# Value tiles in the inversion's late steps, and six idle matmuls among them

## The chip, the cores and the metric

The kernel runs on the 8 cores of one Trainium2 chip. Each core computes 64 of the 512 output rows (tokens) and needs nothing from the other cores. The metric is the device time of the slowest core, in microseconds (us). Cores 0 to 3 lie on one die, 4 to 7 on the other.

## The reference

One layer of a hybrid decoder, for 512 tokens of width 1024 in float32:

```python
xn = rms_norm(h, norm1_w)
p = xn @ w_in                       # one projection for both mixers and both gates
y_a = rwkv7_branch(p_rw, ...)       # delta rule: state' = state*w + (state . -kk) (kk*a) + v k, 8 heads of 64
y_b = mla_branch(q_down, kv_down, k_pe_raw, ...)   # low-rank q and kv, QK norm, rotary key, causal softmax
mixed = sigmoid(g_a) * y_a + sigmoid(g_b) * y_b
h = h + mixed @ w_out
h = h + peer_ffn(rms_norm(h, norm2_w), ...)        # top 16 of 128*128 experts for each of 8 heads
```

The MLA branch needs, of the same 512 tokens, keys `K = rms_norm(kvd @ w_ukv[:, :512])` and values `V = kvd @ w_ukv[:, 512:]`. The RWKV branch is computed in chunks of 64 tokens; its delta rule needs for each chunk and head the inverse of a 64 by 64 unit triangular matrix.

## The kernel before

The program is written engine by engine, with semaphores between them; each engine runs its instructions in the order in which they are written. The stages are: the input projection (to about 104 us), the pair products of the chunks (to 132 us), **the inversion** (132 to 199 us), the scan over 8 chunks (199 to 241 us), the tail with the output projection (to 260 us), then the queries and top-16 searches of PEER, and from 282 us to the end the gathers of expert rows from memory.

The change is in the inversion. It has 22 steps, `n` = 0 to 21, of the same shape on three engines. There are 32 matrices of 64 by 64 for the two halves of the array, in four groups; five levels double the solved block size. In step `n`:

- TensorE (PE) makes `first_product(n)` for n up to 19 (A times the current inverse, 32 matmuls of 64 by 64 on line 618), then `second_product(n - 2)` for n from 2 on (32 more on line 618, or on line 598 in the last four), then whatever `beside_inverse(n)` lists.
- ScalarE (ACT) copies the first product out of PSUM (line 1141). It may do so for step n only when the second product of step n is done, since that one still reads the buffer; and the first product of step n + 1 needs this copy. Then it moves one half of a transposed block to its side (line 1077), and does its own `beside_inverse(n)`.
- VectorE (DVE) adds the second product to the inverse (line 1427, in the last four line 1434), transposes it (lines 1194 and 1195), and does its own `beside_inverse(n)`. The next second product needs that addition.

`beside_inverse` holds the work of the MLA branch: `v_tile` (line 746, one tile of 128 tokens of V: two matmuls of 512 columns), `k_pair` (line 686, two heads of K, also two matmuls of 512 columns), `q_up` (701), `qpe_up` (710), `k_sums` (693), `q_sums` (715, 719), `k_columns` (728), `qpe_swap` (733). On VectorE these are reciprocals of norms (1397, 1404, 1411), the scaling of K (1401) and of q (1407, 1412), and the rotary turn of q (1416 to 1418). On ScalarE they are the copies of V (1112), of K and its squares (1116, 1117), of q (1120, 1121, 1124, 1125) and square roots (1128, 1131, 1133).

A float32 matmul of the program shows as two MATMUL records in the trace: a value tile, two matmuls, is "x4".

SyncE (SP) issues the weight loads in a written order, each behind waits on the engines that free the memory: gate weights `w_gate[0..7]` (1 MB each, line 377), `w_uq` (394, 400), `mla_w_o` (422), `rw_w_o` (426), `w_out` (430), then the PEER query weights (434). POOL makes the level masks (1564), a few small constants (1570 to 1575), and later issues the gathers (1850).

Of the kernel before, what the change touches and what calls it, by code (L numbers as in the profile page):

```python
# [143 lines left out]
def phase_trunk(nc, k, io):  # L144
# [146 lines left out]
    with nc.Block() as block:  # L291
# [40 lines left out]
        mla_dve, MLA_DVE = k.sem("mla_dve"), in_order("down_inverse qd0 qd1 qd2 kvd0 kvd1 kpe_normed kpe q qpe_normed qpe")  # L332
# [5 lines left out]
        def _(sp):  # L338
# [55 lines left out]
            sp.dma_start(w_uqn, io["w_uq_nope"]).then_inc(up_ld, 16)  # L394
            sp.wait_ge(mla_dve, MLA_DVE["kpe"])
            for i in range(1, PAIRS):
                sp.dma_start(kpe[QUARTER[i]], kpe[rope]).then_inc(kpe_spread, 16)
            sp.wait_ge(RV_done, GR)
            sp.wait_ge(x_done, 1)
            sp.dma_start(w_uqp, io["w_uq_pe"]).then_inc(up_ld, 16)  # L400
# [5 lines left out]
            sp.wait_ge(k_done, PAIRS)  # L406
            sp.wait_ge(v_done, TT)
            paced_gate_load(4, 15)
            sp.wait_ge(x_done, 18)
# [41 lines left out]
        def _(pe):  # L451
# [226 lines left out]
            def k_pair(j):  # L678
                if j == 0:
                    pe.wait_ge(V_done, GR)  # L680
                    pe.wait_ge(Vt_out, GR)
# [7 lines left out]
            def k_sums():  # L689
                pe.wait_ge(k_out, PAIRS)  # L690
                pe.wait_ge(v_out, TT - 1)
# [4 lines left out]
            def q_up():  # L696
                pe.wait_ge(v_out, TT)
# [37 lines left out]
            def v_tile(t):  # L735

                if t == 0:
                    pe.wait_ge(ukv_ld, 32)
                    pe.wait_ge(mla_dve, MLA_DVE["kvd1"])
                    pe.wait_ge(KV_out, GR)  # L740
                elif t == 1:
                    pe.wait_ge(mla_dve, MLA_DVE["kpe"])
                else:
                    pe.wait_ge(v_out, t - 1)
                for f in range(KVT):
                    last = pe.matmul(ps[:, 6 + t % 2], kvd[:, f, t * P:(t + 1) * P], w_ukv[:, f, HEADS * NOPE:], start=f == 0, stop=f == KVT - 1)
                last.then_inc(v_done, 1)

            def beside_inverse(n):
                for t in {0: (0, 1), 2: (2,), 3: (3,)}.get(n, ()):  # L750
                    v_tile(t)
                if n in (1, 2, 4, 5):
                    k_pair((1, 2, 4, 5).index(n))
                if n == 8:
                    k_sums()
                if n == 6:
                    q_up()
                if n == 7:
                    qpe_up()
                if n == 10:  # L760
# [1242 lines left out]
```

## Time and profile before

| | |
|---|---|
| median of 3 runs | 494.32 us (493.67 to 495.14) |
| the profiled execution | 495.06 us; its slowest core, 2, has a span of 493.3 us |
| spans of the cores | 484.3 us (core 1) to 493.3 us (core 2) |
| mean granted TensorE clock | 0.784 to 0.810 of full |
| busy share of the span, core 2 | PE 75%, DVE 61%, ACT 30%, POOL 26% |

All times below are microseconds from the first instruction of core 2. The clock column of a stretch is TensorE's granted clock as a share of its full 2.4 GHz; 0.50 is the lower of its two levels, 1.2 GHz. The scan's first product, on line 878, is the first work behind the inversion.

### The profile page before, as it was taken

Reading aid. Unit: us, or ns where it says so; the run is one execution under the profiler, and the core shown is the slowest. Engines: PE = TensorE matmul, PEld = TensorE weight load, DVE = VectorE, ACT = ScalarE, POOL = GpSimd, SP = SyncE. Lnnn points to the kernel's source line nnn. Section 1 sums busy time; section 2 is a strip of 40 time slices with the busy share of each in tenths; the row PEclk is TensorE's granted clock in tenths of the full one; section 3 lists DMA queues with packets and bytes.
Section 4 is the critical chain, followed back from the end, with each engine's and each line's share of the span. In section 5 each row is a group of like instructions: output and inputs, shape, how many; then the busy total and the mean of one; then the engine's idle time right before and its main releaser. Section 6 shows DMA issues by size and latency. Waiting matters only on the chain. (4 is left out here: it accounts for less than half of the span.)

```text
span 493.3 us, 9263 instructions; the slowest of 8 cores (484.3 to 493.3 us)
## 1 busy us (share of the span) xinstructions
PE 369.1 (75%) x3766; PEld 168.9 (34%) x3766; DVE 303.1 (61%) x663; ACT 150.0 (30%) x331; POOL 126.5 (26%) x135
## 2 busy tenths in 40 slices
PE   6898979898899678899987763195666666666654
PEld 2445433477547557455443422020111111111101
DVE  3597968966824785765521799995444344444444
ACT  4369794525537744212201212110000000000000
POOL 2850000002496000000000167077444343430000
PEclk9899999998999956999997995588555555555568
DMA  7816232213333333587999489999999999999994
GB/s 214 275 43 202 100 129 85 86 44 90 107 95 90 88 89 88 134 198 218 329 344 337 171 266 316 343 337 341 342 342 341 312 347 339 332 351 339 341 305 177
DMA packets 20842, 111.30 MB, mean 226 GB/s; under 512 B 2624, under 2 KB 3008, under 8 KB 10688
## 3 DMA queue, kind: packets, MB, share of 16 engines
q0 software_dynamic: 9504, 67.11, 40.2%
q1 hardware_dynamic: 10880, 43.37, 29.2%
q8 instruction: 30, 0.49, 0.4%
q10 hardware_dynamic: 416, 0.23, 0.3%
q14 instruction: 12, 0.10, 0.1%
HBM read 110.24 MB, written 0.26 MB: 224 GB/s over the span
## 5 line engine op out<-in xcount | busy, mean ns | idle before, releaser
L1688 PE MATMUL ps<-arena 128*64 128x512 f32 x256 | 110.9, 967 | 76.2 <-DVE arena L1819 75.5
L1826 DVE CUSTOM_DVE_ANT_0 arena<-arena 128x1024 f32<-128x1024 f32 x64 | 78.4, 1225 | 79.2 <-DMA arena<-in_peer_uv_dram,arena 79.0
L1850 POOL DMA_INDIRECT arena<-in_peer_uv_dram,arena x62 | 72.9, 1175 | 201.5 <-DVE arena L1775 125.9
L1688 PEld LDWEIGHTS ps<-arena 128*64 128x64 f32 x256 | 20.3, 190 | 167.5 <-issue 167.5
L1728 ACT ACTIVATE arena<-arena 128x1 f32<-128x1 f32 x64 | 13.0, 203 | 161.1 <-DVE arena L1826 159.9
L477 PE MATMUL ps<-arena 128*128 128x65 f16 (+2 forms) x408 | 50.1, 281 | 5.2 <-DVE arena L1201 5.2
L1564 POOL TENSOR_TENSOR arena<-arena,consts 128x512 f32<-128x512 f32 x20 | 25.7, 1315 | 91.2 <-PE ps L526 74.7
L477 PEld LDWEIGHTS ps<-arena 128*128 128x128 f16 (+1 forms) x408 | 25.7, 98 | 32.1 <-issue 7.9
L618 PE MATMUL ps<-arena 64*64 64x64 f32 x1152 | 27.4, 251 | 8.5 <-DVE arena L1427 6.0
L618 PEld LDWEIGHTS ps<-arena 64*64 64x64 f32 x1152 | 23.9, 160 | 19.5 <-issue 11.5
L1201 DVE SCALAR_TENSOR_TENSOR arena<-arena 128x1024 f16<-128x1024 f32 (+1 forms) x18 | 21.9, 1219 | 10.1 <-ACT arena L959 10.0
L495 PE MATMUL ps<-arena 128*128 128x512 f32 x48 | 23.0, 624 | 3.3 <-DVE arena L1212 2.0
L1427 DVE TENSOR_TENSOR arena<-ps,arena 128x512 f32<-128x512 f32 x16 | 10.9, 683 | 22.0 <-PE ps L618 21.9
L1141 ACT ACTIVATE arena<-ps 128x512 f32<-128x512 f32 x20 | 11.9, 597 | 29.0 <-PE ps L618 25.7
L1819 DVE TENSOR_SCALAR arena<-consts,arena 128x64 f32<-128x64 f32 x64 | 19.9, 311 | 0.0
L1077 ACT ACTIVATE arena<-arena 64x256 f32<-64x256 f32 x40 | 16.6, 415 | 3.9 <-DVE arena L1366 3.2
L959 ACT ACTIVATE arena<-arena 128x1024 f16<-128x1024 f32 (+1 forms) x18 | 17.5, 973 | 0.0
L819 PE MATMUL ps<-arena 128*64 128x512 f32 x64 | 16.8, 613 | 0.0
L1632 PE MATMUL ps<-arena 128*64 128x512 f32 x64 | 16.5, 662 | 0.0
L495 PEld LDWEIGHTS ps<-arena 128*128 128x128 f32 x48 | 9.1, 201 | 15.7 <-issue 9.2
L598 PE MATMUL ps<-arena 64*64 64x64 f32 x256 | 10.5, 232 | 2.8 <-DVE arena L1474 2.6
L607 PE MATMUL ps<-arena 64*64 64x64 f32 x400 | 9.9, 230 | 2.5 <-DVE arena L1347 0.9
(330 smaller groups left out, 537.0 us busy)
## 6 DMA issues: line engine op xcount, KB each, us to landing
arena<-in_w_in_dram SPq DMA_DIRECT2D x18, 512.0 KB, 4.4
arena<-in_w_gate_dram SPq DMA_DIRECT2D x16, 512.0 KB, 5.0
arena<-in_w_q_dram SPq DMA_DIRECT2D x8, 1024.0 KB, 24.6
arena<-in_w_out_dram SPq DMA_DIRECT2D x8, 512.0 KB, 13.9
arena<-in_xT_dram SPq DMA_DIRECT2D x4, 512.0 KB, 8.2
arena<-in_mla_w_o_dram SPq DMA_DIRECT2D x4, 512.0 KB
arena<-in_rw_w_o_dram SPq DMA_DIRECT2D x4, 512.0 KB
arena<-in_peer_uv_dram,arena POOLq DMA_INDIRECT x66, 47.4
```

The lines of the kernel that those rows point to most:

```text
L477: last = pe.matmul(ps[0:m, bank_of(name), 0:cols.stop - cols.start], w[:, part_of(name), f, 0:m], xs[:, f, cols], start=f == 0 and w is w_ ...
L495: last = pe.matmul(ps[:, bank_of(TILES[n])], ring[n % NRAW][:, f], xw[:, f], start=f == 0, stop=f == KT - 1)
L618: last = pe.matmul(ps[out, bank_ + b, i * C:(i + 1) * C], stationary[rows, s_at + q], moving[rows, m_at + q], start=True, stop=True)
L819: last = pe.matmul(ps[HALF[b], 6 + side], xo[:, f], w_gate[f][:, at_:at_ + T], start=f == 0, stop=f == KT - 1)
L959: act.activation(w_hi[:, part_of(name), :, 0:tile_m(name)], tile_raw(name), ACT.Copy, scale=SCALE).then_inc(w_hi_ready, 1)
L1077: last = act.activation(sides(TmT, g, 1)[HALF[e]], src[HALF[1 - e]], ACT.Copy)
L1201: dve.scalar_tensor_tensor(w_lo[:, part_of(name), :, 0:m], tile_raw(name), SCALE, w_hi[:, part_of(name), :, 0:m], ALU.mult, ALU.subtract). ...
L1564: pool.tensor_tensor(group(dst, g), group(AabT, g), level_mask(f"level{level}_t", slice(0, P), GP), ALU.mult).then_inc(level_ready, 1)
L1688: last = pe.matmul(ps[HALF[b], 5 + b], weights[:, j % 4], rows[s][:, D + b * T:D + (b + 1) * T], start=False, stop=j == PICKS - 1)
L1819: dve.tensor_scalar(weights[:, j % 4], fold, acts[:, j:j + 1], gates[:, j:j + 1], ALU.mult, ALU.mult).then_inc(weight_ready, 1)
L1826: dve.tensor_tensor_reduce(junk, rows[s][:, 0:D], xrep, 1.0, 0.0, ALU.mult, ALU.add, dots[:, j:j + 1]).then_inc(dot_done, 1)
L1850: pool.indirect_dma_start(rows[s], None, io["peer_uv"], bass.IndirectOffsetOnAxis(ap=index[:, j:j + 1], axis=0)).then_inc(row_ld[s], 16)
```

## The change

Four things are moved or added, and the memory banks, semaphores and loads that go with them.

1. The four value tiles leave steps 0 (two), 2 and 3 and go to steps 12, 15, 17 and 19. All use bank 5. ScalarE's copies follow in steps 13, 16, 18 and 20.
2. What was behind them moves forward: `k_pair` from steps 1, 2, 4, 5 to 0, 1, 2, 4; `q_up` from 6 to 3; `qpe_up` from 7 and `k_sums` from 8 to 6; `q_sums` from 10 to 8; `k_columns` from 12, 15 to 11, 14; `qpe_swap` from 17 to 16.
3. New: `keep_busy`, one float32 matmul of a 128 by 128 identity with 512 columns of a constant table, into a bank that nobody reads. It stands in steps 9, 10, 13, 18, 20 and 21.
4. On VectorE the four reciprocals of 128 columns for K go one by one into steps 7, 8, 9, 10; the reciprocal for q is cut into two halves at steps 11 and 14, and its scaling goes to step 17; the work on the rotary part goes from 14 to 10 and from 19 to 18; K's scaling from 13, 14, 16, 17 to 12, 13, 15, 16.

SyncE: the load of `w_uq_pe` follows that of `w_uq_nope` at once; gate row 4, whose memory the value weights use, is loaded when the scan starts, ahead of rows 5 to 7, each now one scan product later; the four loads of `mla_w_o` also wait for one scan product more.

```diff
@@ SyncE
-            sp.wait_ge(x_done, 1)
             sp.dma_start(w_uqp, io["w_uq_pe"]).then_inc(up_ld, 16)
...
-            paced_gate_load(4, 15)
-            sp.wait_ge(x_done, 18)
+            sp.wait_ge(x_done, 17)
...
-            for f in range(5, KT):
-                sp.wait_ge(sa_done, f - 4)
+            for f in range(4, KT):
+                sp.wait_ge(sa_done, f - 3)
                 gate_load(f)
             sp.dma_start(k.x_own, io["x_own"]).then_inc(up_ld, 16)
             for j in range(RT):
-                sp.wait_ge(sa_done, j // 2 + 4)
+                sp.wait_ge(sa_done, j // 2 + 5)
@@ TensorE
             def v_tile(t):
                 if t == 0:
-                    pe.wait_ge(ukv_ld, 32)
-                    pe.wait_ge(mla_dve, MLA_DVE["kvd1"])
-                    pe.wait_ge(KV_out, GR)
-                elif t == 1:
-                    pe.wait_ge(mla_dve, MLA_DVE["kpe"])
+                    pe.wait_ge(mla_act, MLA_ACT["qpe_sd"])
                 else:
-                    pe.wait_ge(v_out, t - 1)
+                    pe.wait_ge(v_out, t)
...
+            def keep_busy(bank_, cols):
+
+                pe.matmul(ps[:, bank_, 0:cols], ident, k.const("chunk_start")[:, 0:cols], start=True, stop=True)
+
             def beside_inverse(n):
-                for t in {0: (0, 1), 2: (2,), 3: (3,)}.get(n, ()):
-                    v_tile(t)
-                if n in (1, 2, 4, 5):
-                    k_pair((1, 2, 4, 5).index(n))
...
+                if n in (9, 10):
+                    keep_busy(4, T)
+                if n == 13:
+                    keep_busy(7, T)
+                if n in (18, 20, 21):
+                    pe.wait_ge(k_ready, PAIRS)
+                    keep_busy(4, T)
+                if n in (0, 1, 2, 4):
+                    k_pair((0, 1, 2, 4).index(n))
+                if n == 3:
+                    q_up()
+                if n == 6:
+                    qpe_up()
+                    k_sums()
                 if n == 8:
-                    k_sums()
...
+                if n in (12, 15, 17, 19):
+                    v_tile((12, 15, 17, 19).index(n))
@@ VectorE
-                if n in (9, 10):
+                if n in (7, 8, 9, 10):
                     dve.wait_ge(mla_act, MLA_ACT["k_sd"])
-                    for t in ((0, 1), (2, 3))[n - 9]:
+                    for t in (n - 7,):
...
-                if n == 11:
+                if n in (11, 14):
+                    half = slice(0, 2) if n == 11 else slice(2, PAIRS)
                     dve.wait_ge(mla_act, MLA_ACT["q_sd"])
-                    link(dve.reciprocal(qn_sd[:, :], qn_sd[:, :]))
+                    link(dve.reciprocal(qn_sd[:, half], qn_sd[:, half]))
+                if n == 17:
                     dve.wait_ge(q_zero, 1)
```

How the order stands on TensorE from the last product before the inversion through its first steps. Here 16 matmuls on line 618 (616 after) are one product. Before:

```order
L544 MATMUL ps<-arena,consts 32x512
L618 MATMUL ps<-arena 64x64 x16
L746 MATMUL ps<-arena 128x512 x4
L618 MATMUL ps<-arena 64x64 x16
L686 MATMUL ps<-arena 128x512 x2
L618 MATMUL ps<-arena 64x64 x32
L746 MATMUL ps<-arena 128x512 x2
L686 MATMUL ps<-arena 128x512 x2
L618 MATMUL ps<-arena 64x64 x32
L746 MATMUL ps<-arena 128x512 x2
```

After, with 684 for `k_pair` and 699 for `q_up`:

```order
L542 MATMUL ps<-arena,consts 32x512
L616 MATMUL ps<-arena 64x64 x16
L684 MATMUL ps<-arena 128x512 x2
L616 MATMUL ps<-arena 64x64 x16
L684 MATMUL ps<-arena 128x512 x2
L616 MATMUL ps<-arena 64x64 x32
L684 MATMUL ps<-arena 128x512 x2
L616 MATMUL ps<-arena 64x64 x32
L699 MATMUL ps<-arena 128x64 x12
L616 MATMUL ps<-arena 64x64 x32
```

The value tiles (746) are gone from between the products, and everything behind them has moved up.

TensorE from `q_sums` to the end of the inversion, before:

```order
L715 MATMUL ps<-arena,consts 128x256
L719 MATMUL ps<-arena 128x128
L618 MATMUL ps<-arena 64x64 x64
L728 MATMUL ps<-arena,consts 128x512 x2
L618 MATMUL ps<-arena 64x64 x96
L728 MATMUL ps<-arena,consts 128x512 x2
L618 MATMUL ps<-arena 64x64 x64
L733 MATMUL ps<-arena 128x128
L618 MATMUL ps<-arena 64x64 x16
L598 MATMUL ps<-arena 64x64 x16
L618 MATMUL ps<-arena 64x64 x16
L598 MATMUL ps<-arena 64x64 x48
```

After, from `k_columns` in step 11 on, with 726 for `k_columns`, 740 for a value tile, 745 for an idle matmul and 731 for `qpe_swap`:

```order
L726 MATMUL ps<-arena,consts 128x512 x2
L616 MATMUL ps<-arena 64x64 x32
L740 MATMUL ps<-arena 128x512 x2
L616 MATMUL ps<-arena 64x64 x32
L745 MATMUL ps<-consts 128x512
L616 MATMUL ps<-arena 64x64 x32
L726 MATMUL ps<-arena,consts 128x512 x2
L616 MATMUL ps<-arena 64x64 x32
L740 MATMUL ps<-arena 128x512 x2
L616 MATMUL ps<-arena 64x64 x32
L731 MATMUL ps<-arena 128x128
L616 MATMUL ps<-arena 64x64 x32
```

Where two to three steps in a row held only their 32 matmuls, each step now has something of 512 columns or `qpe_swap` behind them; the last two value tiles and three idle matmuls follow in the same way.

VectorE from the first reciprocal to the reciprocal for q (1404 before, 1410 after), before:

```order
L1397 RECIPROCAL arena<-arena 128x128 x2
L1427 TENSOR_TENSOR arena<-ps,arena 128x512
L1194 STREAM_TRANSPOSE arena<-arena 128x256
L1195 STREAM_TRANSPOSE arena<-arena 128x256
L1397 RECIPROCAL arena<-arena 128x128 x2
L1427 TENSOR_TENSOR arena<-ps,arena 128x512
L1194 STREAM_TRANSPOSE arena<-arena 128x256
L1195 STREAM_TRANSPOSE arena<-arena 128x256
L1404 RECIPROCAL arena<-arena 128x256
L1407 SCALAR_TENSOR_TENSOR arena<-arena,vecs 64x4x64 x2
```

After, the last of the four reciprocals for K's norm and what follows:

```order
L1402 RECIPROCAL arena<-arena 128x128
L1434 TENSOR_TENSOR arena<-ps,arena 128x512
L1199 STREAM_TRANSPOSE arena<-arena 128x256
L1200 STREAM_TRANSPOSE arena<-arena 128x256
L1402 RECIPROCAL arena<-arena 128x128
L1418 RECIPROCAL arena<-arena 128x128
L1419 SCALAR_TENSOR_TENSOR arena<-arena,vecs 128x128
L1434 TENSOR_TENSOR arena<-ps,arena 128x512
L1199 STREAM_TRANSPOSE arena<-arena 128x256
L1200 STREAM_TRANSPOSE arena<-arena 128x256
L1410 RECIPROCAL arena<-arena 128x128
```

One reciprocal stands in a step where two stood; only step 10 has two and a small scaling.

## Rows read from the trace of the kernel before

**Rows 1.** Timeline of POOL: start, duration (us), line, what, [idle before, releaser].
```profile
155.75 0.21 POOL L1575 COPY arena<-consts 32x32 f32<-32x32 f32 x1
...
281.88 1.18 POOL L1850 DMA_INDIRECT arena<-in_peer_uv_dram,arena  x1 [125.92 <-DVE arena L1775]
```
**Rows 2.** Stretches: busy us of PE, PEld, DVE, ACT, POOL; clock; DMA share; GB/s.
```profile
168.00:172.00 4.00, 2.10 (x97) 1.87 (x96) 3.97 (x7) 2.13 (x5) 0.00 (x0) 1.00 0.54 131
172.00:176.00 4.00, 3.40 (x78) 1.87 (x69) 3.92 (x7) 2.22 (x6) 0.00 (x0) 0.75 0.55 135
192.00:196.00 4.00, 3.16 (x102) 3.00 (x96) 1.54 (x3) 1.68 (x4) 0.00 (x0) 0.69 0.24 87
```
**Rows 3.** Timeline of TensorE in the inversion, columns as in rows 1.
```profile
136.77 1.98 PE L746 MATMUL ps<-arena 128*128 128x512 f32 x4 [1.73 <-DVE arena L1391]
...
156.06 2.89 PE L701 MATMUL ps<-arena 128*128 128x64 f32 x24
158.88 1.16 PE L618 MATMUL ps<-arena 64*64 64x64 f32 x64
159.97 0.88 PE L710 MATMUL ps<-arena 128*32 128x64 f32 x48
...
162.84 1.07 PE L693 MATMUL ps<-arena,consts 128*32 128x512 f32 x8
...
195.67 3.09 PE L598 MATMUL ps<-arena 64*64 64x64 f32 x94
198.55 0.27 PE L878 MATMUL ps<-arena 64*64 64x64 f32 x2
```
**Rows 4.** Timeline of ScalarE: copies of steps 0, 4, 5, 8, 9, 12, 14, 15, 16.
```profile
133.81 0.60 ACT L1141 ACTIVATE arena<-ps 128x512 f32<-128x512 f32 x1
...
150.25 0.60 ACT L1141 ACTIVATE arena<-ps 128x512 f32<-128x512 f32 x1
...
153.25 0.60 ACT L1141 ACTIVATE arena<-ps 128x512 f32<-128x512 f32 x1 [0.92 <-PE ps L618]
...
163.02 0.60 ACT L1141 ACTIVATE arena<-ps 128x512 f32<-128x512 f32 x1 [0.70 <-PE ps L618]
...
165.12 0.60 ACT L1141 ACTIVATE arena<-ps 128x512 f32<-128x512 f32 x1 [0.17 <-PE ps L618]
165.74 0.84 ACT L1077 ACTIVATE arena<-arena 64x256 f32<-64x256 f32 x2
166.61 0.69 ACT L1128 ACTIVATE arena<-ps,eps 128x512 f32<-128x512 f32 x1
...
173.59 0.60 ACT L1141 ACTIVATE arena<-ps 128x512 f32<-128x512 f32 x1 [0.78 <-PE ps L618]
...
181.17 0.60 ACT L1141 ACTIVATE arena<-ps 128x512 f32<-128x512 f32 x1 [1.38 <-PE ps L618]
...
184.01 0.60 ACT L1141 ACTIVATE arena<-ps 128x512 f32<-128x512 f32 x1 [1.38 <-PE ps L618]
...
187.94 0.60 ACT L1141 ACTIVATE arena<-ps 128x512 f32<-128x512 f32 x1 [2.47 <-PE ps L618]
```
**Rows 5.** Timeline of VectorE in steps 10 to 14.
```profile
169.01 0.63 DVE L1427 TENSOR_TENSOR arena<-ps,arena 128x512 f32<-128x512 f32 x1
...
170.37 1.73 DVE L1397 RECIPROCAL arena<-arena 128x128 f32<-128x128 f32 x2
...
173.37 1.71 DVE L1404 RECIPROCAL arena<-arena 128x256 f32<-128x256 f32 x1
175.11 0.98 DVE L1407 SCALAR_TENSOR_TENSOR arena<-arena,vecs 64x256 f32<-64x256 f32 x2
...
183.16 0.94 DVE L1411 RECIPROCAL arena<-arena 128x128 f32<-128x128 f32 x1
```
**Rows 6.** Timeline of SyncE's DMA issues, columns as in rows 1.
```profile
218.61 6.95 SPq L422 DMA_DIRECT2D arena<-in_mla_w_o_dram  x4
```
**Rows 7.** One stretch, columns as in rows 2.
```profile
280.00:284.00 4.00, 3.13 (x24) 2.06 (x26) 3.66 (x15) 1.11 (x3) 1.82 (x2) 1.00 0.00 0
```

More of the change, by code:

```diff
@@ L394, in _ @@
             sp.dma_start(w_uqn, io["w_uq_nope"]).then_inc(up_ld, 16)
+            sp.wait_ge(RV_done, GR)
+            sp.dma_start(w_uqp, io["w_uq_pe"]).then_inc(up_ld, 16)
             sp.wait_ge(mla_dve, MLA_DVE["kpe"])
@@ L415, in _ @@
             sp.wait_ge(tt_out, NX + GR)
-            for f in range(5, KT):
-                sp.wait_ge(sa_done, f - 4)
+            sp.wait_ge(k_done, PAIRS)
+            sp.wait_ge(v_done, TT)
+            for f in range(4, KT):
+                sp.wait_ge(sa_done, f - 3)
                 gate_load(f)
@@ L679, in k_pair @@
                 if j == 0:
-                    pe.wait_ge(V_done, GR)
-                    pe.wait_ge(Vt_out, GR)
+                    pe.wait_ge(ukv_ld, 32)
+                    pe.wait_ge(mla_dve, MLA_DVE["kvd1"])
                     pe.wait_ge(RV_out, GR)
@@ L690, in k_sums @@
                 pe.wait_ge(k_out, PAIRS)
-                pe.wait_ge(v_out, TT - 1)
+                pe.wait_ge(KV_out, GR)
                 for j in range(PAIRS):
@@ L696, in q_up @@
             def q_up():
-                pe.wait_ge(v_out, TT)
+                pe.wait_ge(KV_out, GR)
                 pe.wait_ge(up_ld, 32)
@@ L737, in v_tile @@
                 if t == 0:
-                    pe.wait_ge(ukv_ld, 32)
-                    pe.wait_ge(mla_dve, MLA_DVE["kvd1"])
-                    pe.wait_ge(KV_out, GR)
-                elif t == 1:
-                    pe.wait_ge(mla_dve, MLA_DVE["kpe"])
+                    pe.wait_ge(mla_act, MLA_ACT["qpe_sd"])
                 else:
-                    pe.wait_ge(v_out, t - 1)
+                    pe.wait_ge(v_out, t)
                 for f in range(KVT):
-                    last = pe.matmul(ps[:, 6 + t % 2], kvd[:, f, t * P:(t + 1) * P], w_ukv[:, f, HEADS * NOPE:], start=f == 0, stop=f == KVT - 1)
+                    last = pe.matmul(ps[:, 5], kvd[:, f, t * P:(t + 1) * P], w_ukv[:, f, HEADS * NOPE:], start=f == 0, stop=f == KVT - 1)
                 last.then_inc(v_done, 1)
+            def keep_busy(bank_, cols):
+                pe.matmul(ps[:, bank_, 0:cols], ident, k.const("chunk_start")[:, 0:cols], start=True, stop=True)
             def beside_inverse(n):
-                for t in {0: (0, 1), 2: (2,), 3: (3,)}.get(n, ()):
-                    v_tile(t)
-                if n in (1, 2, 4, 5):
-                    k_pair((1, 2, 4, 5).index(n))
-                if n == 8:
-                    k_sums()
[L756 to L760, printed above, removed]
+                if n in (9, 10):
[12 more added lines that the diff above has]
+                    k_sums()
+                if n == 8:
                     q_sums()
-                if n in (12, 15):
-                    k_columns((12, 15).index(n))
-                if n == 17:
+                if n in (11, 14):
+                    k_columns((11, 14).index(n))
+                if n == 16:
                     qpe_swap()
+                if n in (12, 15, 17, 19):
+                    v_tile((12, 15, 17, 19).index(n))
             def first_product(n):
@@ L1109, in beside_inverse @@
             def beside_inverse(n):
-                for t in {1: (0, 1), 3: (2,), 4: (3,)}.get(n, ()):
+                if n in (13, 16, 18, 20):
+                    t = (13, 16, 18, 20).index(n)
                     act.wait_ge(v_done, t + 1)
-                    act.activation(V[:, t], ps[:, 6 + t % 2], ACT.Copy).then_inc(v_out, 1)
-                if n in (2, 3, 5, 6):
-                    j = (2, 3, 5, 6).index(n)
+                    act.activation(V[:, t], ps[:, 5], ACT.Copy).then_inc(v_out, 1)
+                if n in (1, 2, 3, 5):
+                    j = (1, 2, 3, 5).index(n)
                     act.wait_ge(k_done, j + 1)
@@ L1121, in beside_inverse @@
                     act.activation(qn[:, :], own_view(7), ACT.Copy).then_inc(mla_act, 1)
-                if n == 8:
+                if n == 7:
                     act.wait_ge(mla_pe, MLA_PE["qpe_up"])
@@ L1408, in beside_inverse @@
                     last.then_inc(mla_dve, 1)
-                if n == 14:
+                if n == 10:
                     dve.wait_ge(mla_act, MLA_ACT["qpe_sd"])
```

19 lines of the change are left out of this document (8 added, 11 removed).

## The prediction

> **What bounds the kernel now.** I read the views from the end to the front. The chain that ended last runs through the gathers of expert rows, whose memory traffic fills the last 200 us; the change does not touch them. So the question is when they start. POOL's timeline shows its first gather at 281.88, after 125.92 us in which it waited for VectorE's search alone [rows 1]; at that moment the memory queues are empty (DMA share 0.00 in 280 to 284, [rows 7]). The search hangs on the queries, these on the tail, this on the scan, and the scan on the inversion: its first product stands at 198.55 [rows 3]. Whatever the inversion gains should come out at the end in full, if the loads in between keep up.
>
> The stretches with the clock show what the inversion suffers from [rows 2]. In 168 to 172 TensorE is busy 2.10 of 4 us while VectorE is busy 3.97. In 172 to 176 the granted clock averages 0.75: it has fallen to its lower level of 1.2 GHz. In 192 to 196, with TensorE busy 3.16 of 4, it averages 0.69: it comes back there. About 20 us of the inversion run at half clock.
>
> ScalarE's copy on line 1141 comes once a step, so its starts are the clockwork of the inversion [rows 4]. A step holds 32 matmuls (64 records) of 1.16 us [rows 3] and then a wait for that copy, under which other TensorE work hides:
> - full clock, little else: 163.02 to 165.12, 2.10 us. So about 0.94 us of other work is free, 2.10 - 1.16.
> - full clock with 1.98 us of 512-column work: 150.25 to 153.25, 3.00.
> - half clock, nothing else: 181.17 to 184.01, 2.84. Half clock with `k_columns`: 184.01 to 187.94, 3.93.
>
> VectorE is the other limit. Its addition and two transposes take 169.01 to 170.37, 1.36 us; two reciprocals take 1.73, so one 0.87; the q reciprocal 1.71 (half of it 0.86), its scaling 0.98, the rotary reciprocal 0.94 [rows 5] and its scaling some 0.3, my estimate from a quarter of the columns' work in the rows beside it. Steps 9 to 11 thus cost 3.1 to 4.1 us on VectorE, and this is where TensorE idles and the clock is lost.
>
> **The change, step by step.** I carry the time of ScalarE's copy forward from step 0, at 133.81 [rows 4], at full clock, and take the longest engine in each step.
> - Step 0: `k_pair` (1.98) instead of two value tiles (3.96) with 1.73 of waiting between them [rows 3]. The wait was for the rotated key, needed by the second tile only; now it is first needed by the second product of step 2, after about 138.3, when it has been there since 136.77. Copy 1 at 135.8 (1.98 after copy 0).
> - Steps 1 and 2 with `k_pair`: 3.00 each, 141.8. Step 3 with `q_up` (2.89): 1.16 + 2.89 - 0.14, the overlap that 3.00 shows against 3.14: 3.91, 145.7. Step 4 with `k_pair`: 148.7. Step 5, nothing: 150.8.
> - Step 6: `qpe_up` and `k_sums`, 0.88 + 1.07 = 1.95: 3.0, 153.8.
> - Step 7: TensorE has nothing, but ScalarE has copy, side move, rotary copies and the square root for K: 0.60 + 0.84 + about 0.5 + 0.69 (0.5 is my estimate from the 0.60 of a wider copy) = 2.7, 156.5.
> - Steps 8 and 9: 2.15 and 2.4, where VectorE's 1.36 + 0.87 = 2.23 sets the pace and starts late behind the root: 161.1. Step 10 again 2.15: 163.3. The idle matmuls here (half of 1.98, so 0.99 each) lie beside VectorE and cost nothing.
> - Step 11 inherits VectorE's long step 10: 1.36 + 0.87 + 0.94 + 0.3 = 3.5: copy 12 at 166.8. Before it is at 173.59 [rows 4]. So 6.8 us are in hand at step 12, of which 7.9 are value tiles that still have to be paid.
> - Steps 12, 15, 17 with a value tile: 3.0 each. Steps 13, 14, 16, 18, with an idle matmul, `k_columns` (about 1.05 at full clock, like `k_sums`), `qpe_swap`, an idle matmul: 2.1 each, since these fit into the 0.94 or pass it by 0.1. VectorE needs 1.36 + 0.7 to 1.0 in these steps and keeps up; ScalarE's extra 0.60 for a value copy fits into 2.1 beside 0.60 + 0.84. Sum 9.0 + 8.4 = 17.4: copy 19 at 184.2.
> - The end: value tile 1.98, product 0.58 (half of 1.16), idle 0.99, product 0.58, idle 0.99: 5.1. Scan at 189.3.
>
> Against 198.55 that is 9.2 us earlier. After step 12 the new order needs 22.5 us and the old 198.55 - 173.59 = 25.0, though the new one makes 8 us more of value tiles and 4 us of idle matmuls there: full clock pays for both. What the six idle matmuls cost on the path is 2 x 0.99 at the end and 0.1 in two steps, 2.2 us; those in 9 and 10 lie under VectorE, and the one in 20 might be hidden in part (in the old order the last products took 3.09 us for 94 records [rows 3], more than their work).
>
> I take 0.7 off for small stalls that no row explains, and call the gain 8.5. The profiled execution took 495.06 with a span of 493.3; minus 8.5 is 486.6. The median of the runs lies 0.7 below it, so I forecast 485.8.
>
> Every other edit I cost at nothing. `w_uq_pe` is loaded earlier, which `q_up` in step 3 needs. Without that cover step 3 would wait, at most the 3 us by which 1.2 MB at the 340 GB/s of full traffic would be late. `q_sums` in step 8 (about 156.5) needs a constant that POOL finishes at 155.96 [rows 1]: 0.5 us to spare, and if that is gone a wait of under 1 us.
>
> **The loads behind.** Gate row 4 now loads in the scan, 1 MB or 3 us of full traffic. `mla_w_o`, issued from 218.61 [rows 6], waits for one scan product more, some 5 to 6 us, and holds `rw_w_o` and `w_out` behind it. Everything must have landed before the gathers. In rows 7 the queues are empty from 280 on, against the first gather at 281.88; I read the last weights as landed at about 277. So 4 to 5 us are free, and the shift eats 3 to 5. Bound from below: nothing, my value; from above: 5 us of the gain.
>
> **A rule on the clock that speaks against the change.** First the row: with TensorE busy 3.13 of 4 us the clock is 1.00 [rows 7], and all eight cores run this program side by side. The Trainium skill, page "TensorE: Matmul & The Clock Gate", Part 1, says that once three cores of a die run dense matmuls a current limiter holds the whole die at 13/16 of the clock. By that rule, filling idle time with matmuls on all cores would cost 3/13 of some 50 us of busy time, up to 10 us, and eat the gain. No row here shows such a level, only 1.00, 0.50 and averages across a change; the sum stands without it.
>
> The same page, table at its end, advises against idle gaps between bursts of matmuls as what drops the clock. By that rule the clock would have stayed up before too, in steps of two to three us, and the idle matmuls would be a plain cost of 2.2 us. The trace disagrees: the clock fell behind a stretch with 2.10 of 4 us busy in small pieces [rows 2], so what fills the steps can earn its cost.
>
> **Rivals.**
> - A, the clock falls anyway for a few us. Step 11 is the weak spot: 3.5 us with about 0.58 + 1.05 + 0.58 = 2.2 us of TensorE work, next to 2.10 in the 4 us ahead of the fall [rows 2]. Only cores that meet it badly fall; the value tile of step 12 follows at once, so it should come back soon. Price: two steps at 2.84 instead of 2.10 and a value tile at 3.96 instead of 1.98, 3.5 us. Time 489.3. Chance 0.20.
> - B, slower than before: the clock falls at step 11 or 12 and stays low to the scan, as it did for 20 us. Each half-clock step is its 1.90 (2.84 - 0.94) plus twice its extra work: value tiles 5.9, idle matmuls 3.9, `k_columns` 3.93, swap 2.84: 32.3 for steps 12 to 18, and 9.9 for the end. Scan at 166.8 + 42.2 = 209.0, 10.4 later than before, 504.7. It turns to a loss once about half of these steps run at 1.2 GHz (9.2 of the 19.7 us of difference). For it speaks only that the clock once stayed low; against it, that the low stretch had bare steps and this one has none. Chance 0.08.
> - C, the loads come late: the first gather waits up to 5 us. Time 489 to 490.8. Chance 0.12.
> - D, the change doesn't do what it says: the key or the weights for the first steps are late, or VectorE is behind so far that the reordering gains nothing and the idle matmuls are paid: within 1.5 us of 494.3. Chance 0.07.
>
> **The numbers.** Forecast 485.8 with a chance of 0.53, its own range 483 to 488. The range for 8 in 10 reaches down to 482.5, if the last idle matmuls hide and no stall appears, and up over A and C to 493. I take 0.3%, 1.5 us, for what a measurement of this kernel can tell from no change. Faster by more: the forecast, A, C, a little of D, 0.85. Within: 0.06. Slower: B and a remainder, 0.09.
>
> **What would show it.** In the changed kernel's trace the first product of the scan stands near 189, ScalarE's copies have the distances above, the granted clock is 1.00 in every stretch of 4 us from 133 to 189, and POOL's first gather comes at about 273 with the queues empty before it. I am wrong if the clock falls in the late steps (A, B), if the first gather comes less early than the scan (C), or if the early steps do not shorten.

## The result, and the profile after

The changed kernel takes 491.35 us (median of 20 runs; 489.12 to 502.01), the kernel before 495.2 beside it (20 runs). The ratio is 0.9916, with a 95% interval of 0.9902 to 0.9931: faster by 0.8%, some 4.2 us. The forecast was 485.8, 8.5 us below before. The direction was right, the size was under half. The medians in this document include a few runs in which one die was disturbed, while the ratios leave these out; where the two disagree, the ratio counts. Each ratio is to the kernel before as run beside it: its median was 495.2 us here, 495.25 beside experiments 1 to 4, 495.1 beside 5 to 8 and 496.9 beside 9 to 12.

From the page of the profiled execution (489.9 us): its head, the busy shares, and three rows of its 40 slices of 12.2 us each:

```profile
span 488.1 us, 9287 instructions; the slowest of 8 cores (479.5 to 488.1 us)
...
PE 367.6 (75%) x3778; PEld 164.5 (34%) x3778; DVE 302.3 (62%) x664; ACT 150.3 (31%) x331; POOL 127.6 (26%) x135
...
PE   6899989898898799899887860385666666666655
...
PEclk9999999988899999999997995597555555555557
DMA  7926252113352320778999799999999999999994
```

The clock row is the first to read. The inversion lies in slices 12 to 16, and there it stands at 9: on this core the long stretch at half clock of the kernel before, whose ends [rows 2] show, is gone.

The end of the chain moved with it. POOL's first gather on this core, 5 (start, duration, engine, line, operation, operands, count, idle time before it and its releaser):

```profile
276.73 1.18 POOL L1857 DMA_INDIRECT arena<-in_peer_uv_dram,arena  x1 [121.88 <-DVE arena L1782]
```

It answers to the 281.88 of [rows 1]. To compare eight cores that start at different times, I measure in each from ScalarE's first copy of the inversion ("copy 0", [rows 4]) to the scan's first product. Means over the eight cores, from their traces:

| | before | after |
|---|---|---|
| copy 0 to the scan | 65.4 us (64.7 to 66.0) | 60.25 (57.8 to 62.1) |
| scan to the first gather | 82.5 | 82.0 |
| first gather, from the core's start | 280.3 | 275.15 |
| span | 489.8 | 484.4 |
| lower clock between copy 0 and the scan | 17 to 27 us in every core | 3.4 us in five cores; in core 5 only the last 1.9 us of a stretch that began ahead of copy 0; none in cores 3 and 6 |

So about 5.1 us are won in the inversion, and as much at the gathers: what was won reached the gathers, but less was won than the 9.2 of the sum. And the row has a second message: cores 3 and 6 need 58.0 and 57.8 us, the other six 60.4 to 62.1. TensorE's timeline in step 10 of core 5, one of the six:

```profile
157.65 1.16 PE L616 MATMUL ps<-arena 64*64 64x64 f32 x64
158.75 1.12 PE L745 MATMUL ps<-consts 128*128 128x512 f32 x2
159.80 0.57 PE L616 MATMUL ps<-arena 64*64 64x64 f32 x22
162.53 0.91 PE L616 MATMUL ps<-arena 64*64 64x64 f32 x42 [2.16 <-issue]
163.37 1.13 PE L745 MATMUL ps<-consts 128*128 128x512 f32 x2
```

and the same place in core 3:

```profile
159.68 1.13 PE L745 MATMUL ps<-consts 128*128 128x512 f32 x2
160.73 1.33 PE L616 MATMUL ps<-arena 64*64 64x64 f32 x64
162.00 1.13 PE L745 MATMUL ps<-consts 128*128 128x512 f32 x2
```

Core 5 stops for 2.16 us in the middle of a product, after 22 of its 64 records. No semaphore stands there; "issue" means that it waited for nothing the profile names. Core 0 stops behind the same 22 records for 2.78; over the six cores it is 1.95 to 3.6. The kernel before breaks off at its own 22nd record too, but for 0.29 to 0.84 us in its eight cores. Its core 2:

```profile
160.91 0.57 PE L618 MATMUL ps<-arena 64*64 64x64 f32 x22
162.05 0.85 PE L618 MATMUL ps<-arena 64*64 64x64 f32 x42 [0.57 <-issue]
```

The DMA queues show what it waited for. Core 0 has its gap from 158.55 to 161.33. Its queues in 154 to 158.5 (queue and kind: packets, MB, share of the 16 engines):

```profile
q1 hardware_dynamic: 134, 0.94, 92.2%
```

and in 158.5 to 162:

```profile
q8 instruction: 1, 0.02, 2.3%
q1 hardware_dynamic: 14, 0.01, 1.4%
```

Queue 8 brings the program, one packet of 16 KB every 4 to 5.5 us here where nothing holds it up. The two halves of gate row 2 run back to back from 153.8 to 159.3, no instruction packet starts among them in 154 to 158.5, and the next comes at 158.6, 7.2 us after the last. It takes 1.3 us, and TensorE goes on 1.4 us after its end. The same 1.35 to 1.5 us stand between packet and restart in all six cores, and in all six the packet starts among the last packets of the second half. In cores 3 and 6 it starts at the border between the two halves (at 158.3 and 156.0, each within 0.4 us of it), and TensorE does not stop for over 0.4 us.

How late the packet is shows against kernels with no weight load in these steps (experiments 5 and 9 to 12 below). There, in the cores that pass copy 0 at the full clock, the same packet starts 21.8 to 24.3 us after copy 0. Here the first half starts at 21.3 to 21.8 and the second ends at about 27, and the packet starts at 26.0 to 27.2 in the six cores that stop and at 23.6 and 23.8 in the other two.

In five of the six the clock falls behind the gap. Core 7 in stretches of 4 us (busy time and count for PE, PEld, DVE, ACT, POOL; granted clock; DMA share; GB/s):

```profile
158.00:162.00 4.00, 2.25 (x56) 1.32 (x56) 3.88 (x8) 2.16 (x5) 0.00 (x0) 1.00 0.74 160
162.00:166.00 4.00, 1.88 (x43) 1.76 (x44) 0.28 (x1) 0.23 (x1) 0.00 (x0) 0.75 0.03 4
166.00:170.00 4.00, 4.00 (x88) 1.72 (x91) 3.90 (x8) 2.33 (x6) 0.00 (x0) 0.82 0.52 131
```

VectorE and ScalarE stand still with it in 162 to 166 (0.28 and 0.23 of 4 us): every step hangs on the stopped product.

### The profile page after: what moved, and what is told of

It is laid out like the page before. It is cut to its first block and busy times, and to the rows that moved or that the text cites. A ratio compares the mean times of both kernels' runs of the same rounds, so it can differ in the third digit from the quotient of the medians.

```text
span 488.1 us, 9287 instructions; the slowest of 8 cores (479.5 to 488.1 us)
## 1 busy us (share of the span) xinstructions
PE 367.6 (75%) x3778; PEld 164.5 (34%) x3778; DVE 302.3 (62%) x664; ACT 150.3 (31%) x331; POOL 127.6 (26%) x135
## 5 line engine op out<-in xcount | busy, mean ns | idle before, releaser
L1695 PE MATMUL ps<-arena 128*64 128x512 f32 x256 | 112.5, 980 | 80.5 <-DVE arena L1826 80.4
L1695 PEld LDWEIGHTS ps<-arena 128*64 128x64 f32 x256 | 20.6, 192 | 172.3 <-issue 172.3
L1206 DVE SCALAR_TENSOR_TENSOR arena<-arena 128x1024 f16<-128x1024 f32 (+1 forms) x18 | 20.8, 1158 | 9.9 <-ACT arena L963 9.8
L616 PE MATMUL ps<-arena 64*64 64x64 f32 x1152 | 22.7, 224 | 5.1 <-issue 2.8
L616 PEld LDWEIGHTS ps<-arena 64*64 64x64 f32 x1152 | 19.6, 137 | 17.7 <-issue 11.2
L1146 ACT ACTIVATE arena<-ps 128x512 f32<-128x512 f32 x20 | 12.0, 598 | 21.3 <-PE ps L616 18.4
L823 PE MATMUL ps<-arena 128*64 128x512 f32 x64 | 16.8, 613 | 0.0
L1639 PE MATMUL ps<-arena 128*64 128x512 f32 x64 | 16.4, 657 | 0.0
L493 PEld LDWEIGHTS ps<-arena 128*128 128x128 f32 x48 | 8.6, 190 | 14.8 <-issue 8.6
L605 PE MATMUL ps<-arena 64*64 64x64 f32 x400 | 10.4, 239 | 3.1 <-issue 1.4
L596 PE MATMUL ps<-arena 64*64 64x64 f32 x256 | 9.9, 221 | 2.4 <-DVE arena L1481 2.3
## 6 DMA issues: line engine op xcount, KB each, us to landing
arena<-in_w_q_dram SPq DMA_DIRECT2D x8, 1024.0 KB, 26.9
```

What stands on the lines that cost most here:

```text
L493: last = pe.matmul(ps[:, bank_of(TILES[n])], ring[n % NRAW][:, f], xw[:, f], start=f == 0, stop=f == KT - 1)
L616: last = pe.matmul(ps[out, bank_ + b, i * C:(i + 1) * C], stationary[rows, s_at + q], moving[rows, m_at + q], start=True, stop=True)
L823: last = pe.matmul(ps[HALF[b], 6 + side], xo[:, f], w_gate[f][:, at_:at_ + T], start=f == 0, stop=f == KT - 1)
L1206: dve.scalar_tensor_tensor(w_lo[:, part_of(name), :, 0:m], tile_raw(name), SCALE, w_hi[:, part_of(name), :, 0:m], ALU.mult, ALU.subtract). ...
L1639: last = pe.matmul(ps[HALF[b], 1 + l % 2], hwT[:, i, HALF[b]], k.w_q[l][b][:, i], start=i == 0, stop=i == 3)
L1695: last = pe.matmul(ps[HALF[b], 5 + b], weights[:, j % 4], rows[s][:, D + b * T:D + (b + 1) * T], start=False, stop=j == PICKS - 1)
```

## The experiments

Theory 1: TensorE's instruction packet queues behind a weight load; where the load is long and the stretch uses its instructions up fast, TensorE stops, and then may lose its clock. Rivals: the gap belongs to the dense order itself, whatever the loads do; or VectorE's long steps 9 to 11 lose the clock, as I had feared ahead of the result. Each kernel is an edit of the changed one unless said otherwise. "To the scan" is the distance from copy 0, mean over cores.

| kernel | median, us | ratio to before [95%] | to the scan |
|---|---|---|---|
| before | 495.2 | 1 | 65.4 |
| after | 491.35 | 0.9916 [0.9902, 0.9931] | 60.25 |
| 1 halves apart | 489.65 | 0.9887 [0.9864, 0.9910] | 59.5 |
| 2 halves apart, no idle matmul | 489.07 | 0.9857 [0.9830, 0.9883] | 58.3 |
| 3 no idle matmul | 490.67 | 0.9900 [0.9879, 0.9922] | 60.6 |
| 4 before, halves joined | 495.13 | 0.9982 [0.9965, 0.9999] | 64.2 |
| 5 loads late | 491.14 | 0.9908 [0.9869, 0.9946] | 60.35 |
| 6 loads late, three idle | 490.37 | 0.9858 [0.9804, 0.9911] | 57.8 |
| 7 loads late, no idle | 493.94 | 0.9865 [0.9821, 0.9908] | 58.6 |
| 8 before with idle matmuls | 494.62 | 0.9989 [0.9964, 1.0014] | 63.0 |
| 9 loads in the scan, three idle | 487.16 | 0.9815 [0.9785, 0.9845] | 55.6 |
| 10 loads in the scan, no idle | 489.35 | 0.9842 [0.9806, 0.9879] | 56.2 |
| 11 loads in the scan, six idle | 497.28 | 0.9873 [0.9831, 0.9915] | 57.7 |
| 12 loads in quarters, three idle | 485.26 | 0.9768 [0.9738, 0.9797] | 55.2 |

(9 and 11: means of cores 0 to 5. In the profiled executions of these two, cores 6 and 7 stood at a granted clock of 0.81 from about 120 us to 229, and needed 61.5 to 65.0 us to the scan.)

### 1. The two halves of a gate row kept apart

```diff
-            paced_gate_load(2, 7)
-            paced_gate_load(3, 11)
+            paced_gate_load(2, 9)
+            paced_gate_load(3, 13)
```

> The changed kernel, with the two halves of gate row 2 issued at first products 9 and 11 and those of row 3 at 13 and 15, instead of 7, 9 and 11, 13; nothing else. Theory 1 (the stall of 2 to 3.6 us in step 10 is TensorE's instruction fetch, held up behind two half rows that are issued back to back when POOL's masks are done): the stall goes in all cores, the clock stays at 1.00 from 135 to 193 in all cores, the scan starts about 58 us after ScalarE's first copy in every core instead of 60 to 62, and the ratio to before is 0.985 to 0.987. Theory 2 (the stall is the work of step 10 itself, or of the instructions there, whatever the loads do): it stays, ratio 0.992 as measured.

Seven of eight cores still have a gap, now of 1.4 to 1.95 us, and the clock falls in four. Core 1 has none and starts the scan at 57.8; its instruction packet starts at 155.2, ahead of the half at 155.8. In the other seven it starts near the half's end, 24.9 to 25.6 us after copy 0. With one half (80 packets, 2.4 to 3.0 us) in its way the packet is less late than with two, and the stop is shorter, but it is not gone as I had expected. This half also runs 1 us or more later than the first one did, so its length and its place were not separated.

### 2. The same, without idle matmuls

> As the first run, and without all six idle matmuls. If the idle matmuls hold the clock (theory F): it falls once or twice for some us in steps 9 to 14, the scan starts 59 to 61 us after the first copy, ratio 0.987 to 0.992. If they only cost (theory N: the wide products that stand in the late steps are enough): clock 1.00 throughout, three matmuls of 1.1 us off the end of the path, scan about 55 us after the first copy, ratio about 0.979 to 0.982.

One run, two populations. Cores 1, 2 and 7 have no gap in step 10, keep the clock and reach the scan at 55.6 to 55.9. Cores 0, 3, 4 and 5 have it (1.3 to 2.1 us), then 10.2 us of lower clock, and need 60.1 to 60.8; core 6 lies between. The gap costs more through the clock than by itself.

### 3. Only the idle matmuls left out

```diff
-                if n in (9, 10):
-                    keep_busy(4, T)
-                if n == 13:
-                    keep_busy(7, T)
-                if n in (18, 20, 21):
-                    pe.wait_ge(k_ready, PAIRS)
-                    keep_busy(4, T)
```

> The changed kernel without its six idle matmuls, loads as in the changed kernel. Under theory N with the stall left in: the clock falls in about as many cores as now, for as long, and the time is 2 to 3 us better than the changed kernel, ratio 0.985 to 0.987. Under theory F: the clock falls in more cores and for longer, ratio 0.992 or worse.

All eight cores have a gap (1.8 to 4.0 us; in core 7 a step or two later), and all lose the clock, seven of them for 10.2 us. Core 5, with the longest gap, in stretches of 4 us:

```profile
160.00:164.00 4.00, 0.96 (x36) 0.96 (x40) 0.62 (x1) 0.00 (x0) 0.00 (x0) 0.73 0.02 4
164.00:168.00 4.00, 3.13 (x82) 2.53 (x76) 3.47 (x7) 2.04 (x5) 0.00 (x0) 0.50 0.58 135
168.00:172.00 4.00, 4.00 (x69) 2.30 (x66) 2.89 (x5) 1.50 (x4) 0.00 (x0) 0.50 0.15 47
172.00:176.00 4.00, 3.13 (x101) 1.93 (x102) 2.65 (x6) 1.94 (x5) 0.00 (x0) 0.99 0.37 88
```

With the idle matmuls the lower clock lasted 3.4 us. Yet the times are the same within their intervals: the six idle matmuls win back 6.8 us of half clock and stand in the way for about what that is worth.

### 4. The kernel before, with its gate row 2 in one piece

```diff
-            paced_gate_load(2, 7)
+            sp.wait_ge(x_done, 9)
+            gate_load(2)
```

> The kernel before, with both halves of gate row 2 issued together once first product 9 is done, instead of at 7 and 9; nothing else. Theory 1: a stall of 1 to 3.5 us without a releaser appears on TensorE inside a product within 6 us behind the load, where before had 0.3 to 0.6, and the time is 0 to 3 us longer. Theory 2: no such stall, ratio 1.000.

There is no "issue" gap over 0.7 us in steps 8 to 11 of any core, and no loss. The waits for VectorE there are 1.06 to 1.16 us in seven cores, against 1.04 in most cores before. So the load does no harm here, though it came out longer than meant: the first half of gate row 3 follows at once, 1.57 MB in 8 to 9 us. But the instruction packet within it starts 33.4 to 35.4 us after copy 0, and 33.3 to 35.0 in the kernel before: this load did not make it late. That a late packet would do less harm in the old order, which uses its instructions up more slowly, was therefore not tested; experiment 4 shows only that a long load need not make one late.

### 5. No load before step 11's product is done

```diff
-            paced_gate_load(2, 7)
-            paced_gate_load(3, 11)
-            sp.wait_ge(x_done, 17)
+            paced_gate_load(2, 12)
+            paced_gate_load(3, 16)
```

> The changed kernel with gate rows 2 and 3 issued at first products 12, 14, 16 and 18 instead of 7, 9, 11 and 13, so that between about 10 us and 32 us after ScalarE's first copy no load runs at all. Theory (TensorE's instruction fetch of 16 KB stands in the queue behind the load packets): the gap of 1.9 to 3.6 us in the first product of step 10 is gone in all eight cores, the clock falls in none, and the scan starts 57.8 to 58.2 us after copy 0 in every core (now 57.8 to 62.1, mean 60.3); the time falls by 2 to 3 us, to about 488.8. Rival (the instruction supply is too slow for so dense a stretch, whatever the loads do): the gaps stay, 60.3 on the mean, 491.3. Third possibility: the loads only move the same gap to steps 13 to 18: scan start still 60, gaps there.

The gap in step 10 is gone in all eight cores, and the fall of the clock behind it too; the order alone does not make it. But the third possibility came true. Core 0:

```profile
158.10 1.51 PE L615 MATMUL ps<-arena 64*64 64x64 f32 x64
...
171.24 1.16 PE L615 MATMUL ps<-arena 64*64 64x64 f32 x64
173.77 1.98 PE L739 MATMUL ps<-arena 128*128 128x512 f32 x4 [1.37 <-issue]
```

The product at 158.10 runs through; instead seven of eight cores stop for 1.2 to 1.5 us ahead of the value tile of step 15, and two for 1.1 and 1.5 in the last products. The gap went where the loads went, and the time stayed. In core 0 the packet landed at 172.3, 1.5 us ahead of the restart.

### 6 and 7. Late loads with three idle matmuls, and with none

Those left in experiment 6 are in steps 9, 10 and 13.

> The same late loads, and the idle matmuls of steps 18, 20 and 21 left out; those of steps 9, 10 and 13 stay. Theory: these three stand on the path with 0.7 to 1.0 us each, since no wait is left there for them to hide in, and the clock, full by then, does not need them: scan start at 55.6 to 56.0 in every core, 2 us less than with all six; time about 487. Rival (they keep the clock up in the last steps): a fall behind step 18, scan start 58 or later, no gain against the kernel with all six.

> The same late loads and no idle matmul at all. Theory (the clock falls only behind a gap in the instruction supply): no gap, no fall, scan start 55.6 to 55.9 in every core, time about 487, the same as with the three in steps 9, 10 and 13. Rival (steps 9 to 11 lose the clock by themselves, VectorE being the limit there): the clock is low for 3.4 to 10.2 us in most cores, scan start 57.4 to 60.5, time 488.5 to 490.

Without the last three the scan comes 2.5 us earlier on the mean (60.35 to 57.8). 55.6 was not reached, since the gaps in step 15 and at the end stay. With none at all the clock falls for 3.4 or 6.8 us in six of eight cores, in five of them without any gap over 1.1 us: that only a gap loses the clock was wrong. The times of 6 and 7 cannot be told apart.

### 8. The kernel before with idle matmuls alone

One in each of its bare steps 9, 11, 13, 14 and 16; nothing moved.

> The kernel before with idle float32 matmuls of 512 columns in its five bare steps 9, 11, 13, 14 and 16, and nothing moved. If the idle matmuls alone are half of the gain: the low clock of 17 to 27 us shrinks to 10 or less, scan start at 61 to 63 after copy 0 (now 65.4), time 3 us lower, about 492. Rival (the gain is the move alone, and the idle matmuls only cost their 0.9 us each at low clock): low clock as long as before, 66 to 68, time 495 to 498.

The lower clock shrinks to 6.8 us (3.4 in one core), and the scan comes 2.4 us earlier after copy 0. The time did not follow: 0.9989. In its profile copy 0 stands 0.5 us later on the mean, and from the scan to the gather it takes 83.4 us instead of 82.5. The second comes from four cores: 2 to 5 stood at a granted clock of 0.81 for 62 to 71 us behind 248 us and needed 84.5 to 85.4, while the other four needed 82.0 to 82.1. Why the time did not follow stays open. The move alone (experiment 3) brings the scan 4.8 us earlier, both together 5.1: they do not add up. But both contain the stop of step 10; where no load stands beside it the move alone brings 9.2 (experiment 10).

### 9, 10, 11. No weight load between step 5 and the scan

```diff
-            paced_gate_load(2, 7)
-            paced_gate_load(3, 11)
...
-            for f in range(4, KT):
-                sp.wait_ge(sa_done, f - 3)
+            for f in range(2, KT):
+                sp.wait_ge(sa_done, (1, 1, 2, 2, 3, 4)[f - 2])
```

> The changed kernel without any load in the dense part: gate rows 2 and 3 leave the inversion and are issued in the scan (rows 2 to 7 at scan products 1, 1, 2, 2, 3, 4), and the idle matmuls of steps 18, 20 and 21 are left out. If the instruction fetch behind load packets is the one cause of TensorE's gaps over 1.1 us, none is left between copy 0 and the scan except beside the mask's small load, and the scan starts 55.6 to 56.3 us after copy 0 in all eight cores. The price could come in the scan, where 6 MB now follow one another: if nothing, the scan to first gather stays at 82 us and the time is 487; if TensorE's fetches are late there, it grows by 1 to 5 us, time 488 to 492.

> The same with no idle matmul at all. Tells whether the clock needs them when no gap in the instruction supply disturbs the steps. Theory after the last runs: VectorE's long steps 9 to 11 lose the clock in about half of the cores for 3.4 to 6.8 us; scan start 55.7 in the cores without and 57.5 to 59 in those with it; time 1 us above that with three idle matmuls. Rival: no fall without gaps, 55.7 in all.

> The same with all six idle matmuls, that is the changed kernel with only its two gate rows moved into the scan. The scan starts at 57.8 to 58.2 in all cores: 2.1 more than with three, the price of those in steps 18, 20 and 21. This is what the change itself is worth when no load meets a fetch: 7.4 of the 9.2 us that I had expected.

In no core of the three is there a gap over 1.1 us between copy 0 and the scan. With three idle matmuls the scan starts at 54.8 to 55.1 in four cores, and at 56.8 and 56.9 in two that enter at the lower clock (they lose it ahead of copy 0, as core 3 of the kernel before does too). With all six it is 57.4 to 57.7 in five cores (59.0 in the one that enters at the lower clock): the last three cost 2.5 us. With none, two cores lose the clock on the way. Core 2 of experiment 10:

```profile
156.00:160.00 4.00, 1.86 (x83) 1.43 (x75) 3.52 (x7) 2.40 (x6) 0.00 (x0) 0.89 0.00 0
160.00:164.00 4.00, 3.50 (x68) 2.32 (x68) 3.90 (x8) 2.55 (x6) 0.00 (x0) 0.50 0.01 4
164.00:168.00 4.00, 4.00 (x68) 2.63 (x67) 2.90 (x7) 1.49 (x4) 0.00 (x0) 0.50 0.02 4
```

and core 0 of experiment 9:

```profile
159.00:163.00 4.00, 4.00 (x123) 2.35 (x116) 3.93 (x8) 3.45 (x8) 0.00 (x0) 1.00 0.02 4
163.00:167.00 4.00, 3.00 (x116) 2.00 (x106) 3.93 (x8) 1.53 (x4) 0.00 (x0) 1.00 0.01 4
```

VectorE is full in both (3.5 to 3.9). Where TensorE was busy 1.86 of 4 us, it came to 0.50; with the idle matmuls of steps 9 and 10 under VectorE's work it kept 1.00. Those are an insurance that costs nothing on the path; the last three are a pure price. The moved loads have a price of their own in the scan: 84.2 us from the scan to the gather in experiment 9, in cores that all stood clear of the 0.81.

### 12. The loads in quarters

```diff
-            paced_gate_load(2, 7)
-            paced_gate_load(3, 11)
-            sp.wait_ge(x_done, 17)
+            for i in range(8):
+                sp.wait_ge(x_done, 11 + i)
+                sp.dma_start(w_gate[2 + i // 4][QUARTER[i % 4]], io["w_gate"][2 + i // 4][QUARTER[i % 4]]).then_inc(gate_ld[2 + i // 4], 16)
```

> The changed kernel with gate rows 2 and 3 in eight quarters of 0.25 MB, one at each of the first products 11 to 18, and without the idle matmuls of steps 18, 20 and 21. A quarter keeps the queues full for 1.3 us, a half for 2.6, so a fetch can be late by 1.3 us at most: theory gaps of at most 1.1 us, scan start 56 to 57.5, time 487 to 488.5, and the scan behind undisturbed. Rival (any load in the queue costs the same): gaps of 1.2 to 2 us in steps 12 to 18 as with the halves at 12 to 18, 490.4.

485.26 us, 2.3% under the 496.9 beside it: the lowest ratio of all, though its interval still touches that of experiment 9, and below what I had expected. All eight cores reach the scan at 54.9 to 55.5, without a gap over 1.1 us or a fall of the clock. TensorE on core 5, in steps 9 and 10 and in the last two:

```profile
155.79 1.13 PE L745 MATMUL ps<-consts 128*128 128x512 f32 x2
156.84 1.20 PE L616 MATMUL ps<-arena 64*64 64x64 f32 x64
157.97 1.12 PE L745 MATMUL ps<-consts 128*128 128x512 f32 x2
...
182.40 1.98 PE L740 MATMUL ps<-arena 128*128 128x512 f32 x4
184.32 2.02 PE L596 MATMUL ps<-arena 64*64 64x64 f32 x62
```

The product of step 10, at 156.84, is whole. The queues in 157.5 to 160, with the first quarter:

```profile
q1 hardware_dynamic: 46, 0.25, 29.1%
q8 instruction: 1, 0.02, 3.1%
```

A quarter and an instruction packet pass within 2.5 us, and TensorE runs on. The packet that came late in the changed kernel starts 21.8 to 24.3 us after copy 0 in the eight cores, and the first quarter at 27.3 or later, so no quarter stood in its way. Later packets do start among quarters (core 0, at 174.1), and no stop over 1.1 us follows. From the scan to the gather it takes 82.2 us, about as before. Against experiment 6 the piece size and the first issue point differ, against experiment 9 the place of the loads; which of size and timing matters more was not separated.

## Why the prediction was right in direction and wrong in size

**Where the gain comes out: right.** About 5.1 us in the inversion, as much at the first gather.

**The sum, steps 0 to 12: right.** Core 0 of experiment 11 has all that the change contains and no load in its way. Its copies 1, 3, 5, 7, 9, 10 and 12 stand 1.8, 7.9, 14.8, 19.7, 24.7, 26.9 and 32.5 us after copy 0. Forecast were 2.0, 8.0, 14.9, 20.0, 24.9, 27.3 and 33.0.

**"Product 0.58 (half of 1.16)" in the last four steps: mis-sized by half.** Core 5 of the changed kernel at the end of the inversion:

```profile
187.27 1.98 PE L740 MATMUL ps<-arena 128*128 128x512 f32 x4
189.19 1.15 PE L596 MATMUL ps<-arena 64*64 64x64 f32 x32
190.27 1.12 PE L745 MATMUL ps<-consts 128*128 128x512 f32 x2
191.32 1.15 PE L596 MATMUL ps<-arena 64*64 64x64 f32 x32
192.40 1.12 PE L745 MATMUL ps<-consts 128*128 128x512 f32 x2
```

32 records take 1.15 us here (1.10 two steps earlier), twice the half of 1.16 that I had. Four such products are 2.1 us more than I had. My own rows had it: 94 records in 3.09 us on line 598 [rows 3], 1.05 for 32. I read them as matmuls that waited, and halved another line's number. The two lines differ in which halves of the array they use in turn and in the banks they write; which of the two makes the difference was not tried. With this term the forecast of 55.5 becomes 57.6, and the core of experiment 11 shows 57.5.

**The idle matmuls on the path: nearly right.** 2.2 us forecast, 2.5 measured (experiment 9 against 11); each takes 1.12, not half of 1.98. That those in steps 9 and 10 cost nothing was right.

**"0.7 off for small stalls that no row explains": the second failed term.** Its place was taken by one stall of 1.95 to 3.6 us in six of eight cores, with a fall of the clock behind five of them: 60.25 on the mean instead of 57.5, 2.8 us. Rows for it were to be had: the stop of 0.57 us in core 2's own timeline, queue 8 of the page, and the issue points of the gate rows. I had weighed the loads only by when they land.

**The clock at 1.00 from 133 to 189: right in cores 3 and 6 only.** (Core 5 enters at the lower level.) Rival A had nearly the time, 489.3 against the 490.2 that the ratio makes of 494.32, and the wrong cause: it let VectorE's step 11 lose the clock. In the changed kernel it was lost behind a late instruction packet, so it is luck that the time came near A's. A's mechanism exists, experiments 7 and 10 show it, but in kernels without the idle matmuls. Rival B, the long half clock, came up in no core.

**The loads behind, rival C: nothing lost, as forecast.** 82.0 us against 82.5.

**The level of 13/16: rightly left out, but it exists.** The profiled executions of the kernel before and of the changed one never show it. Those of all experiments but 1 and 3 do, in pairs of neighbouring cores, in most of them from 242 us on; experiments 2, 7 and 10 have no idle matmul, so it does not need them. In experiment 9 it held cores 6 and 7 through the inversion while cores 4 and 5 of the same die had none of it, so it was not the whole die. Cores 5 and 6 there:

```profile
160.00:164.00 4.00, 3.55 (x95) 2.15 (x87) 3.93 (x7) 2.04 (x5) 0.00 (x0) 1.00 0.02 4
160.00:164.00 4.00, 3.12 (x128) 2.81 (x120) 1.81 (x4) 2.83 (x7) 0.17 (x1) 0.81 0.01 4
```

The prediction's price for it was also a little low: 3/13 of 50 us is 11.5, not "up to 10".

**The numbers together.** To the scan, the forecast's 55.5 with 2.1 for the products and 2.8 for the stop and its clock gives 60.4, and 60.25 was measured. In the time, 9.2 less these two leaves 4.3, and the ratio gives 4.2; that this fits so well is partly luck. The sum starts from core 2, which reached the scan 0.7 us sooner than the mean core. On the mean about 5.1 us were won, and where the whole run lost 1 us of them again no run settles. With the 0.7 taken off beforehand the miss is 8.5 - 4.2 = 4.3. The range of 482.5 to 493 held the time.

**What a late instruction packet costs.** An instruction packet of 16 KB that started 7.2 us after the one before it stopped TensorE for 2.78 us, and without loads beside it no stop was over 1.1 us. The Trainium skill, page "Runtime: NRT & Kernel Launch", section "Instruction fetch mechanics", says that instructions come in blocks of 16 KiB over a DMA queue of their own and that crossing into the next block is "mostly hidden". On the block the trace agrees; on the cost it agrees in experiments 9 to 12 and disagrees in the changed kernel. The trace also has the packet at the end of the second of two halves in six cores, at the border between them in two, and near the end of a single half in seven cores of experiment 1. The Trainium skill, page "DMA: Bandwidth & Descriptors", section "Queues, rings and completion order", says that a DMA engine goes round its queues and changes only when a whole packet of several descriptors is through. If one load's share of an engine is such a packet, what counts by that rule is how much a single load puts on one engine; the starts at the borders and ends of the halves agree with it. Without loads the packet comes at 21.8 to 24.3 us after copy 0 and the border stands at about 24, so a packet due just behind it would have the whole second half to wait for. Which core's packet was due when no run shows.

## What to carry to other kernels

Before small matmuls are packed more densely, look at which weight loads run beside them: here a load of 0.5 to 1 MB held up the 16 KB of program that TensorE needed next, and a stop of 2 us could cost the clock as well. Smaller loads at less dense places, and idle matmuls only under another engine's work, brought the ratio from 0.9916 to 0.9768, more than the reordering itself had. And a product is priced from its own line's row, never from a sister's.

## What the runs showed of the hardware that I had not expected

- A late instruction packet shows as an "issue" gap on TensorE. All such gaps of 1.0 us or more in the inversions of the fourteen traces end 1.3 to 1.6 us after a packet of queue 8 has landed; these packets took 1.1 to 1.5 us.
- 64 records of 64 by 64 cost 1.16 us on line 616, and 32 cost 1.10 to 1.15 on line 596, at full clock.
- Behind a gap of 2 to 4 us the lower clock lasted 10.2 us (6.8 in one core) where the next steps were bare and 3.4 us where they held idle matmuls; in two cores of experiment 10 it came for 6.8 and 10.2 us without a gap over 1.1 us.
- A third level, 0.81, came and went in pairs of neighbouring cores while other cores of the same die stood at 1.00.
